# Input stored by token half; the last output units and the first two up projection pairs worked in another order

## The diff under test

The input buffers are laid out by token half, so that all of one half's columns lie together. The last two output units are worked half by half, (unit 14, half 0), (15, 0), (14, 1), (15, 1), each into a bank of its own, and the forms are made in the order 0, 5, 1, 2, 3, 4, 6. The first two pairs are worked together: products 0 and 5 of both, then the others of pair 0, then those of pair 1. Four of the additions of weight blocks of these pairs move from VectorE to GpSimd. The lists of ScalarE and VectorE for pairs 0, 1 and 2 are rewritten; all from pair 3 on is as it was.

```diff
     o = 0
-    XH, o = place("x_high", [P, KT, T], F32R, o)
-    XL, o = place("x_low", [P, KT, T], F32R, o)
+    XH, o = place("x_high", [P, 2, KT, HALF], F32R, o)
+    XL, o = place("x_low", [P, 2, KT, HALF], F32R, o)
...
+    FORM_ORDER = [0, 5, 1, 2, 3, 4, 6]
+    OPENING = [(0, 0), (0, 1), (5, 0), (5, 1), (1, 0), (2, 0), (3, 0), (4, 0), (6, 0), (1, 1), (2, 1), (3, 1), (4, 1), (6, 1)]
+
+    def turn_of(i, qc):
+
+        return OPENING.index((i, qc)) if qc < 2 else FORMS * qc + i
+    ENDING = [(14, 0), (15, 0), (14, 1), (15, 1)]
+    ENDING_BANKS = {(14, 0): BZ, (15, 0): PA, (14, 1): T1, (15, 1): PB}
+    ENDED = 2 * (U_OUT + KT - 2)
...
-            if qc >= 2:
+            if qc == 2:
+                sp.wait_ge(wf_lo, turn_of(6, 0) + 1)
+            elif qc > 2:
                 sp.wait_ge(wf_lo, at(FORMS * (qc - 1), it, FORMS * LOOPED))
...
-                ins = mm3(PJ[x][:, 0:HALF], WH[s][:, w], WL[s][:, w], XH[:, kt, t], XL[:, kt, t], kt == 0, kt == KT - 1)
+                ins = mm3(PJ[x][:, 0:HALF], WH[s][:, w], WL[s][:, w], XH[:, x, kt, :], XL[:, x, kt, :], kt == 0, kt == KT - 1)
...
         second_out(0, FILL)
         first_out(READY, KT)
         second_out(FILL, KT)
-        for c in range(U_OUT + 2, U_OUT + KT):
+        for c in range(U_OUT + 2, U_OUT + KT - 2):
             project(0, c)
             project(1, c)
+        for m, x in ENDING:
+            c = U_OUT + m
+            s = c % 2
+            if x == 0:
+                pe.wait_ge(lo_done, c + 1)
+            if m == KT - 1:
+                pe.wait_ge(half_read, ENDED - 1 + x)
+            for kt in range(KT):
+                w = slice(kt * P, (kt + 1) * P)
+                ins = mm3(ENDING_BANKS[m, x][:, 0:HALF], WH[s][:, w], WL[s][:, w], XH[:, x, kt, :], XL[:, x, kt, :], kt == 0, kt == KT - 1)
+            ins.then_inc(half_done, 1)
...
+        for i, q in OPENING:
+            product(i, q)
+            if (i, q) == (5, 1):
                 pe.wait_ge(acc_done, 1 + KT)
                 pe.wait_ge(half_read, 2 * (U_OUT + KT))
                 sums(ACC)
-        for q in range(1, GT):
+        for q in range(2, GT):
...
-        out_step(U_OUT + 14)
+        hi(U_OUT + KT - 1)
+
+        def scale_half(m, x):
+            t = slice(x * HALF, (x + 1) * HALF)
+            act.wait_ge(half_read, ENDED + ENDING.index((m, x)) + 1)
+            act.activation(hb(m, x * HALF, HALF), XR[m % 2][:, t], ACT.Copy, scale=GF[:, m:m + 1]).then_inc(scaled, 1)
+
+        def last_square(m):
+            act.wait_ge(acc_done, m + 1)
+            act.activation(SQ[:, :], XR[m % 2][:, :], ACT.Square).then_inc(hsq_done, 1)
...
@@ -1226,13 +1259,13 @@
             if n >= 4:
                 act.wait_ge(product_done, at(n - 3, it, FORMS * LOOPED))
             else:
-                act.wait_ge(half_done, 2 * (U_OUT + 15 + n // 2))
+                act.wait_ge(half_done, ENDED + 3 + n // 2)
...
-        weight_hi(0, 0)
-        weight_hi(1, 0)
-        act.wait_ge(half_read, 2 * (U_OUT + KT))
-        act.activation(hb(KT - 1), XR[1][:, :], ACT.Copy, scale=GF[:, KT - 1:KT]).then_inc(scaled, 1)
-        act.wait_ge(half_done, 2 * (U_OUT + KT))
-        act.wait_ge(scaled, HK)
-        form_high(0, 0)
-        form_high(0, 1)
-        act.wait_ge(acc_done, KT)
-        act.activation(SQ[:, :], XR[1][:, :], ACT.Square).then_inc(hsq_done, 1)
-        act.wait_ge(diff_done, 4 * HK)
-        for i in range(1, FORMS):
+        scale_half(14, 0)
+        scale_half(15, 0)
+        act.wait_ge(scaled, KT)
+        for i in (0, 5):
             form_high(i, 0)
             form_high(i, 1)
-            if i == 4:
-                snap(0, 0)
-            elif i == 5:
-                snap(1, 0)
-            elif i == 6:
-                snap(2, 0)
-            if i >= 2:
-                weight_hi(i, 0)
+        scale_half(14, 1)
+        last_square(14)
+        weight_hi(0, 0)
+        weight_hi(0, 1)
+        act.wait_ge(diff_done, 5 * 4)
+        form_high(1, 0)
+        scale_half(15, 1)
+        weight_hi(5, 0)
+        act.wait_ge(diff_done, 5 * HK)
+        form_high(1, 1)
+        last_square(15)
+        weight_hi(5, 1)
+        form_high(2, 0)
+        form_high(2, 1)
+        weight_hi(1, 0)
+        snap(0, 0)
+        form_high(3, 0)
+        form_high(3, 1)
+        weight_hi(2, 0)
+        form_high(4, 0)
+        form_high(4, 1)
+        weight_hi(3, 0)
+        act.wait_ge(scaled, KT + 2)
+        form_high(6, 0)
+        form_high(6, 1)
+        snap(1, 0)
+        weight_hi(4, 0)
+        snap(2, 0)
+        weight_hi(6, 0)
+
+        def second_segment():
+
+            weight_hi(1, 1)
+            snap(3, 0)
+            weight_hi(2, 1)
+            act.wait_ge(ms_done, 4)
+            act.activation(RN[:, :], RN[:, :], ACT.Sqrt).then_inc(sqrt_done, 1)
+            weight_hi(3, 1)
+            snap(0, 1)
+            weight_hi(4, 1)
+            act.wait_ge(conv_in, 32)
+            affine(1, 0, 0)
+            snap(1, 1)
+            weight_hi(6, 1)
+            affine(0, 0, 0)
+            snap(2, 1)

...
-            if it is None and qc == 1:
-                act.wait_ge(ms_done, 4)
-                act.activation(RN[:, :], RN[:, :], ACT.Sqrt).then_inc(sqrt_done, 1)
-                act.wait_ge(conv_in, 32)
+            if it is None and qc == 2:
+                gate(0)
             weight_hi(2, qc, it)
...
-        for q in range(1, GT):
+        second_segment()
+        for q in range(2, GT):
...
+        def first_difference(k):
+
+            dve.wait_ge(scaled, k + 1)
+            count.mark(dve.tensor_tensor(EF[0][:, k, :], hb(k, 0, HALF), hb(k, HALF, HALF), ALU.subtract))
+
+        def early_difference(k, ready):
+
+            dve.wait_ge(scaled, ready)
+            count.wait()
+            count.mark(dve.tensor_tensor(EF[2][:, k, :], EF[0][:, k, :], hb(k + HK, 0, HALF), ALU.subtract))
+
+        def late_differences(k, ready):
+
+            dve.wait_ge(scaled, ready)
+            count.wait()
+            h21, h22 = hb(k, HALF, HALF), hb(k + HK, HALF, HALF)
+            count.mark(dve.tensor_tensor(h21, h22, h21, ALU.subtract))
+            count.mark(dve.scalar_tensor_tensor(EF[1][:, k, :], EF[0][:, k, :], -1.0, h22, ALU.mult, ALU.subtract))
+            count.mark(dve.tensor_tensor(EF[2][:, k, :], EF[2][:, k, :], h22, ALU.add))
...
+        lo(U_OUT + KT - 1)
+
+        def ending(m, x):
+            if x == 0:
+                dve.wait_ge(xr_in[m % 2], 16 * (m // 2 + 1))
+            dve.wait_ge(half_done, ENDED + ENDING.index((m, x)) + 1)
+            t = slice(x * HALF, (x + 1) * HALF)
+            dve.tensor_tensor(XR[m % 2][:, t], ENDING_BANKS[m, x][:, 0:HALF], XR[m % 2][:, t], ALU.add).then_inc(half_read, 1)
+
+        def both_low(i):
+            form_low(i, 0)
+            form_low(i, 1)
+        ending(14, 0)
+        first_difference(5)
+        early_difference(5, 14)
+        late_differences(5, 14)
+        first_difference(6)
+        first_difference(7)
+        early_difference(6, 15)
+        ending(15, 0)
+        early_difference(7, 16)
+        both_low(0)
+        both_low(5)
+        ending(14, 1)
+        late_differences(6, 17)
         weight_lo(0, 0)
+        weight_lo(0, 1)
         add(0, 0)
-        add(1, 0)
-        differences(5)
+        ending(15, 1)
+        late_differences(7, 18)
+        weight_lo(5, 0)
+        both_low(1)
+        weight_lo(5, 1)
         weight_lo(1, 0)
         add(2, 0)
-        differences(6)
-        out_step(U_OUT + 15, nxt=False)
-        form_low(0, 0)
-        differences(7)
-        form_low(0, 1)
-        for i in range(1, FORMS):
-            form_low(i, 0)
-            form_low(i, 1)
-            if i >= 2:
-                weight_lo(i, 0)
-            if i == 2:
-                add(3, 0)
+        both_low(2)
+        weight_lo(2, 0)
+        both_low(3)
+        weight_lo(3, 0)
+        both_low(4)
+        weight_lo(4, 0)
+        both_low(6)
+        weight_lo(6, 0)
...
+        def second_segment():
+
+            evict(0, 0)
+            weight_lo(1, 1)
+            evict(1, 0)
+            evict(2, 0)
+            add(2, 1)
+            weight_lo(2, 1)
+            weight_lo(3, 1)
+            dve.wait_ge(sqrt_done, 2)
+            dve.reciprocal(RN[:, :], RN[:, :]).then_inc(rn_done, 1)
+            dve.wait_ge(rn_done, 2)
+            weight_lo(4, 1)
+            evict(3, 0)
+            add(3, 1)
+            weight_lo(6, 1)
+
         def segment(q, qc, it=None):

             back = (q - 1, qc - 1, it)
             weight_lo(0, qc, it)
             add(0, qc, it)
-            if it is not None or qc >= 2:
+            if it is None and qc == 2:
+                add(1, qc)
+                weight_lo(1, qc)
+                taps(1, 0, 0)
+                taps(0, 0, 0)
+                evict(0, 1)
+            else:
                 multiply(qc - 2, it)
-            evict(0, qc - 1, it)
-            add(1, qc, it)
-            weight_lo(1, qc, it)
```

(68 more changed lines are left out.)

26 lines of the change are left out of this document (12 added, 14 removed).

## What the kernel has to compute

```python
h = x + jnp.concatenate([o_a, o_b], axis=-1) @ w_out
f, conv_new = conv_ffn(rms_norm(h, g_ffn_norm), conv_s0, w_up, w_conv, b_conv, w_down)
...
u = x @ w_up                       # 2048 -> 2 * 5632
u_ext = jnp.concatenate([conv_s0.astype(u.dtype), u], axis=1)
c = b_conv
for j in range(CONV_W):
    c = c + w_conv[j] * u_ext[:, j:j + t]
a, val = jnp.split(c, 2, axis=-1)
y = (jax.nn.silu(a) * val) @ w_down
```

## Where the time went without the edit

| what | before |
|---|---|
| timed runs, median (range) | 2436.53 us (2435.48 to 2436.8) |
| span of the profiled execution | 2434.2 us |
| PE busy | 2378.4 us (98%) |
| DVE busy | 1669.1 us (69%) |
| ACT busy | 1040.4 us (43%) |
| POOL busy | 581.3 us (24%) |
| mean granted TensorE clock | 0.993 |

### One profiled run, no edit

The page is one execution under the profiler, slowest core; times in us unless marked ns, Lnnn a source line. Parts: engine busy times, 40 slices in busy tenths (PEclk is TensorE's granted clock), DMA queues, the critical chain, the costliest instruction groups (busy, mean ns, idle before and its releaser), DMA issues.

```text
span 2434.2 us, 46299 instructions
## 1 busy us (share of the span) xinstructions
PE 2378.4 (98%) x19508; PEld 2316.2 (95%) x19508; DVE 1669.1 (69%) x2237; ACT 1040.4 (43%) x1401; POOL 581.3 (24%) x710
## 2 busy tenths in 40 slices
PE   8999999999999999799999999999999999999996
PEld 7988999999999999699999999999999999999995
DVE  7333334353545433988888888888888788888876
ACT  5222222323325222555545555555545535556553
POOL 0000001000000111144444444444444302222232
PEclk9999999999999999899999999999999999999998
DMA  6656666556652777166666666676666757777663
GB/s 258 223 209 248 234 251 227 183 201 234 237 226 81 241 249 230 49 189 218 224 211 192 221 206 218 218 229 218 215 212 199 264 159 170 184 191 178 147 149 105
DMA packets 332207, 492.68 MB, mean 202 GB/s; under 512 B 16032, under 2 KB 301280, under 8 KB 317920
## 3 DMA queue, kind: packets, MB, share of 16 engines
q1 hardware_dynamic: 299008, 429.51, 52.4%
q0 software_dynamic: 32992, 60.21, 10.5%
HBM read 436.24 MB, written 165.11 MB: 247 GB/s over the span
## 4 chain that ended last, share of the span: by engine, by line
PE 92%; DVE 3%; DMA 1%; ACT 1%; POOL 1%; issue 1%; SPq 0%; DVEq 0%; POOLq 0%; ACTq 0%
PE bPA L634 5%; PE bPB L634 5%; PE bPB L635 5%; PE bPA L636 5%; PE bPB L636 5%; PE bPA L635 5%; PE bSB L968 4%; PE bSB L969 4%; PE bSB L967 4%; PE bSA L968 3%; PE bSA L969 3%; PE bSA L967 3%; PE bZ L968 2%; PE bZ L967 2%; PE bT L968 2%; PE bZ L969 2%
## 5 line engine op out<-in xcount | busy, mean ns | idle before, releaser
L634 PE MATMUL bPA<-x_high,w_high 128*128 128x272 f32 x976 | 290.9, 298 | 3.7 <-DVE x_low L1573 2.0
L634 PE MATMUL bPB<-x_high,w_high 128*128 128x272 f32 x976 | 284.1, 291 | 0.0
L635 PE MATMUL bPB<-x_low,w_high 128*128 128x272 f32 x976 | 281.9, 289 | 0.0
L636 PE MATMUL bPA<-x_high,w_low 128*128 128x272 f32 x976 | 281.6, 289 | 0.0
L636 PE MATMUL bPB<-x_high,w_low 128*128 128x272 f32 x976 | 281.3, 288 | 0.0
L635 PE MATMUL bPA<-x_low,w_high 128*128 128x272 f32 x976 | 280.6, 288 | 0.0
L1440 DVE TENSOR_TENSOR w_low<-w_raw,w_high 128x2048 fp32r<-128x2048 f32 x63 | 149.6, 2375 | 137.1 <-ACT w_high L1055 137.1
L1732 DVE TENSOR_TENSOR w_low<-up_raw,w_high 128x1024 fp32r<-128x1024 f32 x154 | 187.7, 1219 | 55.3 <-ACT w_high L1230 55.3
L1732 DVE TENSOR_TENSOR w_low<-w_raw,w_high 128x1024 fp32r<-128x1024 f32 x154 | 188.0, 1221 | 51.8 <-ACT w_high L1230 51.8
L967 PE MATMUL bSA<-form_high,w_high 128*128 128x272 f32 x704 | 204.3, 290 | 10.4 <-DVE residual_low L1803 7.8
L967 PE MATMUL bSB<-form_high,w_high 128*128 128x272 f32 x704 | 203.6, 289 | 6.9 <-ACT sum L1238 6.9
(11 more groups left out here) (483 smaller groups left out, 7549.1 us busy)
## 6 DMA issues: line engine op xcount, KB each, us to landing
out_v_sample<-in_cache_swa_v SPq DMA_DIRECT2D x112, 584.0 KB, 8.1
out_k_sample<-in_cache_swa_k SPq DMA_DIRECT2D x112, 584.0 KB, 7.9
w_raw<-in_w_in_units SPq DMA_DIRECT2D x47, 1024.0 KB, 5.1
up_raw<-in_w_up SPq DMA_DIRECT2D x44, 1024.0 KB, 8.1
w_raw<-in_w_up SPq DMA_DIRECT2D x44, 1024.0 KB, 8.8
cache_set<-in_k_sets SPq DMA_DIRECT2D x16, 1792.0 KB, 9.0
cache_set<-in_v_sets SPq DMA_DIRECT2D x16, 1792.0 KB, 7.5
up_raw<-in_w_down SPq DMA_DIRECT2D x24, 1024.0 KB, 7.9
```

The lines of the kernel that those rows point to most:

```text
L634: pe.matmul(out, w_h, x_h, start=first, stop=False)
L635: pe.matmul(out, w_h, x_l, start=False, stop=False)
L636: return pe.matmul(out, w_l, x_h, start=False, stop=last)
```

## Measured

New time over old: 1.004, so close to no change.

The changed kernel takes 2446.62 us (median of five runs, 2446.44 to 2446.78) where the kernel before took 2436.53 us: 10.1 us more, a ratio of 1.004 with a 95% interval of 1.0029 to 1.0051. The forecast was 2433 us. One run of one experiment further down (2588.41 us at a mean granted clock of 0.846, where the other runs of all kernels show 0.991 to 0.996) is left out of its median.

The account below looks back on a forecast made before the run. TensorE was taken as bound by what feeds it, through two waits and half clock after each. Removing 9 and 4 us and giving back 3 and about 7 us saves 3 us: 2433 us, between 2425 and 2439 us.

Parts of the forecast that it names:

- The opening of the up projection: First two pairs: about 9 us of waits and slow clock removed, 4 us less backlog, 3 us of stalls given back.
- the new wait: Pair 2, product 2: held for up to 7 us more, with another fall of the clock.
- its sum: Whole kernel: 9 us and 4 us removed, 3 us and about 7 us given back; 3 us saved.
- 9 and 4 saved, 3 given back: First two pairs: 9 us at the first wait, 4 us less backlog, against 3 us of stalls.
- the wait for the first low form: TensorE's first wait, 7.0 us: goes, because half 0 is ready two half units early.
- the wait for a snap behind an affine: TensorE's second wait, 6.9 us: does not go but moves ahead of pair 1's product 3.
- the late multiply: Pair 0's convolution and multiply come about 25 us after the reciprocal, not 18, because pair 2's weights precede them.
- some 4 us earlier: VectorE's list: the reciprocal comes some 4 us earlier; 4 us less backlog counted as removed.
- a way of being wrong, at 2 us: GpSimd's additions slow VectorE's list by 2 us; if both later waits also cost the clock, 2441 us.
- the small stalls: VectorE close to saturated, about 3.6 us a form against 2.9 us a product: some 3 us of stalls remain.
- 2.9 us for a product: TensorE: a product of 24 matmuls takes 2.9 us, from a recorded 82 matmuls per 10 us.
- at stake: First two pairs: 14 products and two sums want about 42 us but end 66 us after the projection; about 24 us.

## Review

### Why the prediction was wrong

The kernel became 10.1 us slower; 3.5 us faster was forecast. (The up projection works in pairs of seven products each, numbered 0 to 6; a snap is ScalarE's copy of a bank, for which the next product into that bank waits, and the affines, taps, gate and multiply are the convolution and what follows it, on a pair's outputs.) The main cause is in three parts, read off the two traces. A new wait of 6.2 us at product 2 of pair 2, with the slow clock behind it, costs 8.1 us. The output projection ends 5.4 us later, most of it because the new layout makes every matmul of the projections slower. The opening of the up projection, which was to win 10 us and pay for all this, won 3.7. The forecast had the new wait; the steps that failed are the layout, for which its sum has no term, and the size of the saving in the opening.

The table counts, for the up projection, the time beyond 3.0 us a product of 24 matmuls (and 0.7 us for the two sums of squares):

| stretch | before | after | difference | in the forecast's sum |
|---|---|---|---|---|
| to the last matmul of the output projection | | | +5.4 us | no term |
| from there to the wait for a snap in pair 1 | 14.5 us | 10.8 us | -3.7 us | -10 us (9 and 4 saved, 3 given back) |
| that wait, the slow clock and small stalls behind it | 8.6 us | 9.1 us | +0.4 us | 0 |
| wait in pair 2 with the slow clock behind it | 0 | 8.1 us | +8.1 us | +7 us |

The sum is 10.2 us; the forecast's was -3.

- **Right: the waits.** The forecast said that the wait for the first low form would go, that the wait for a snap behind an affine would move to product 3 of pair 1, and that the late multiply would hold product 2 of pair 2 for up to 7 us with another fall of the clock. The trace shows 0, 6.2 and 6.2 us. Moving the snaps ahead of the affines took 3.1 us off; moving the taps, the gate and the multiply of the first pair ahead of pair 2's weights took 6.8 us off and left the kernel 3.3 us slower than the one before instead of 10.1.
- **Wrong: the layout was taken as free.** The sum has no term for it. Alone it made the kernel 4.5 us slower (2441.32 against 2436.79 us). A unit of 96 matmuls takes 12.11 instead of 12.03 us throughout the projections, and a fall of the clock at the start of the output projection (1.7 us) comes on top in its trace. The price hangs on where the operands lie in memory: with the low part of the input, and all behind it, 64 bytes further on the same layout takes 12.00 us a unit and 2433.15 us in all, while moving only what lies behind it, the weights among it, leaves the slow 12.11 us.
- **Wrong: the reciprocal "some 4 us earlier", which is in the opening's saving.** It began 8.1 us later, and 2.7 us later when counted from the start of the projection's last matmul (42.5 us behind it instead of 39.8). GpSimd's four additions are 3.0 us of the 6.7 us between forecast and trace: the forecast counted them only as a way of being wrong, at 2 us. Three of them made VectorE's list 2.1 to 2.2 us longer each and one 1.5 us, 8.0 us in sum, where VectorE would have needed 1.2 us for each, 4.9 us for the four. TensorE waited 3.6 us before product 3 of pair 0 for it, and the clock fell there too. With the additions back on VectorE the kernel was 2.2 us faster, and the reciprocal began 39.5 us behind that matmul: only 0.3 us sooner than before, so most of the 4 us is missing without them too.
- **Mis-sized: the small stalls.** The forecast gave back 3 us for them in the opening. From 983 to 1025 us the trace has stalls of 0.7, 1.6, 3.8, 0.2, 0.7 and 0.7 us, together 7.7 us, and 2.5 us of slow clock behind the longest. With the additions on VectorE the opening still loses 8.3 us; which steps of the lists make that up was not followed further. The forecast's 2.9 us for a product, from the 82 matmuls that touch a window of 10 us, is a little short too: products begin 3.0 us apart, so about 23 us were at stake and not 24.

With the three lists put right together (additions on VectorE, snaps ahead of the affines, multiply ahead of pair 2's weights) the kernel took 2435.07 us, 2.1 us less than the kernel before. Whether the new order of the products is worth anything in itself is not shown. The old kernel with nothing but pair 1's lists reordered was 3.7 us under before (2433.38 us), and the old order in the new layout with the 64 bytes 4.0 us under (2433.15 us). If these two add, which no run tried, that is 7.7 us without the new order; with it, all repairs and the 64 bytes it was 8.2 us (2428.84 us).

What stays open: why the pitch depends on the place of the low part (0, 64 and 128 bytes gave 126.1, 125.0 and 125.6 ns in the new layout; without a shift the distance to the high part is 34816 bytes in both layouts, and no run moved the high part), and why the clock falls near 805 us, at the start of the output projection, in some traces and not in others whose gap there is just as long (2.36 to 2.40 us between two matmuls with and without a fall).

### What to carry to other kernels

When a change removes the first of several waits, follow every later item that the same lists order: a wait for work that has not moved comes back at the next product that needs it, and here one more item (the multiply) had to go ahead before the gain stayed. Work given to an idle engine is only free if that engine does not stop the busy one: look at the durations of the busy engine's instructions beside it before counting it as saved. A new layout of a matmul's operand should be timed by itself, with a small shift or two, since its price is spread over every matmul and shows in no list of waits.

### What the runs showed of the hardware

The place in memory of the moving operands (the input's high and low part) that TensorE streams in turn changed the time of an otherwise waitless matmul of 272 float32 columns by up to 0.9%: 12.00, 12.05 and 12.11 us for 96 matmuls with the low part shifted by 64, 128 and 0 bytes in the new layout, 12.03 and 12.01 us at 0 and 64 in the old one. Over the kernel, the shift of 64 bytes, which moves all that lies behind too, was worth 8.2 us in the new layout and 1.8 us, not clear of the uncertainty, in the old one.

An addition of 128x1024 float32 on GpSimd made VectorE's steps beside it 2.1 to 2.2 us longer in three of four cases (1.5 us in the fourth), more than the 1.2 us that VectorE takes to do it.
